# Four heads of a step in two banks instead of four, for query tiles 0 and 1 of the prompt attention of layer b

**Trace summary.** How to read it: one execution, slowest core, us unless ns; L and a number is a source line. 1 busy time by engine, 2 the same in 40 slices (tenths; PEclk the granted TensorE clock), 3 DMA queues, 4 the chain that set the end, 5 groups by cost and what they waited for, 6 DMA issues and landing times. The chain is left out here.

```text
span 1219.9 us, 20957 instructions
## 1 busy us (share of the span) xinstructions
PE 1173.0 (96%) x7934; PEld 763.1 (63%) x7934; DVE 458.9 (38%) x1193; ACT 395.7 (32%) x926; POOL 301.8 (25%) x418
## 2 busy tenths in 40 slices
PE   8999999999899999899999999999998999999998
PEld 4676676577687773455445667565557868686643
DVE  2333333000255641244222213666753363635510
ACT  4111111111366630222212324665653342434200
POOL 1666665000000000068433002554540000000000
PEclk9999999999999999999999999999999999999899
DMA  7333334486120699325678953202009757545801
GB/s 272 138 138 138 148 141 171 174 286 224 49 96 2 245 389 350 106 103 173 217 251 317 394 148 119 85 2 70 2 1 239 211 143 206 157 152 148 198 23 52
DMA packets 85885, 197.61 MB, mean 162 GB/s; under 512 B 9834, under 2 KB 37402, under 8 KB 84634
## 3 DMA queue, kind: packets, MB, share of 16 engines
q1 hardware_dynamic: 85786, 196.27, 48.1%
HBM read 185.56 MB, written 73.28 MB: 212 GB/s over the span
## 5 line engine op out<-in xcount | busy, mean ns | idle before, releaser
L466 PE MATMUL bank<-region,la_hT 128*128 128x512 f32 x640 | 284.4, 600 | 0.8 <-DMA region<-in_a_w_in 0.8
L466 PEld LDWEIGHTS bank<-region,la_hT 128*128 128x128 f32 x640 | 173.2, 275 | 94.4 <-issue 43.8
L1429 PE MATMUL bank<-region,lb_oT 128*128 128x512 f32 (+1 forms) x448 | 185.7, 569 | 0.4 <-DVE lb_oT L268 0.4
L1429 PEld LDWEIGHTS bank<-region,lb_oT 128*128 128x128 f32 x448 | 83.4, 190 | 86.9 <-issue 83.0
L1737 PE MATMUL bank<-cs_chunks_turned,region 128*128 128x252 f32 x512 | 121.8, 383 | 3.2 <-DVE cs_chunks_turned L1802 2.3
L1737 PEld LDWEIGHTS bank<-cs_chunks_turned,region 128*128 128x128 f32 x512 | 93.7, 192 | 17.2 <-DVE cs_chunks_turned L1802 4.5
L1802 DVE COPY cs_chunks_turned<-bank 64x512 f32<-64x512 f32 x64 | 43.7, 683 | 69.0 <-PE bank L1721 68.8
L1804 ACT ACTIVATE cs_chunks_turned<-bank 64x512 f32<-64x512 f32 x64 | 37.9, 593 | 95.0 <-PE bank L1721 94.8
L545 POOL TENSOR_TENSOR pa_swapped<-pa_normed,pa_tables 128x256 f32<-128x256 f32 (+1 forms) x60 | 50.1, 854 | 68.0 <-DVE pa_normed L560 68.0
L2148 POOL TENSOR_SCALAR ab_probs<-ab_probs,ab_rec,lb_gates 128x128 f32<-128x128 f32 (+3 forms) x96 | 58.0, 619 | 33.7 <-DVE ab_rec L2194 33.6
L500 ACT ACTIVATE pa_squares<-bank 128x512 f32<-128x512 f32 (+1 forms) x30 | 16.0, 533 | 150.4 <-PE bank L466 142.8
(11 more groups left out here) (345 smaller groups left out, 1784.8 us busy)
## 6 DMA issues: line engine op xcount, KB each, us to landing
region<-in_a_w_in SPq DMA_DIRECT2D x9, 2048.0 KB, 8.0
out_new_dil_s<-in_cache_dil SPq DMA_DIRECT2D x8, 2032.0 KB, 13.1
region<-in_cache_dil SPq DMA_DIRECT2D x13, 1024.0 KB, 12.8
region<-in_b_w_in SPq DMA_DIRECT2D x6, 2048.0 KB, 7.8
lb_qp<-in_cache_nsa_paged SPq DMA_DIRECT2D x32, 256.0 KB, 4.4
region<-in_cache_nsa_paged SPq DMA_DIRECT2D x32, 256.0 KB, 4.3
sb_sel_keys<-in_cache_nsa_paged SPq DMA_DIRECT2D x64, 128.0 KB, 3.4
sb_sel_values<-in_cache_nsa_paged SPq DMA_DIRECT2D x64, 128.0 KB, 4.4
```

Of the source, the lines that this page charges most:

```text
L466: ins = nc.tensor.matmul(U[u.v % 3][:, :], permuted(hT[:, k, :], u.g, u.t), W[:, u.c % 2, k, :], start=(k == 0), stop=(k == KC - 1))
L1429: ins = nc.tensor.matmul(U[u.v % 3][:, 0:n], hT[:, k, u.t * P:(u.t + 1) * P], weight_rows(u, k), start=(k == 0), stop=(k == KC - 1))
```

**Timings so far.**

| what | value |
|---|---|
| median of 3 runs (lowest, highest) | 1220.61 us (1219.66, 1222.33) |
| span of the profiled execution | 1219.9 us |
| PE busy | 1173.0 us, 96% |
| PEld, weight loads | 763.1 us, 63% |
| DVE, VectorE | 458.9 us, 38% |
| ACT, ScalarE | 395.7 us, 32% |
| POOL, GpSimd | 301.8 us, 25% |
| mean granted TensorE clock | 0.996 |

**Task.**

```python
def layer_b_prompt(x, norm_g, w_in, q_gain, k_gain, pe, w1, w2, w_out):
    pos = jnp.arange(S)
    q_c, q_r, rows, wrows, gates, z = project_b(rms_norm(x, norm_g), w_in, q_gain, k_gain, pos)
    o_c, o_s = nsa_cmp_sel(q_c, q_r, rows, pos, k_gain, pe, w1, w2)   # compressed, selected blocks
    o_w, _ = band_attention(q_r, wrows[:, :, 0], wrows[:, :, 1], WIN_B)
    y = x + nsa_output(o_c, o_s, o_w, gates, z, w_out)

def masked_attend(s, mask, v, eqn):
    s = jnp.where(mask, s, -jnp.inf)
    m = jnp.max(s, axis=-1, keepdims=True)
    ...
    e = jnp.exp(s - m)
    den = jnp.sum(e, axis=-1, keepdims=True)
    p = e / jnp.maximum(den, TINY)
    out = jnp.einsum(eqn, p.astype(v.dtype), v)
```

**Change tried.** Steps with four heads of the tiles 0 and 1 are marked `short`. Their heads 0 and 2 share one bank of scores and one bank of turns, heads 1 and 3 another. All four scores, masks and exponentials come in the first half of the round; VectorE waits for all four scores before its first mask. There are two turns with two heads each, and two copies of 2N columns instead of four of N. The second half of the round holds nothing of a short step.

```diff
@@ -1937,6 +1937,7 @@
             b.cmp, b.win, b.half = kind == 4, kind in (2, 3), kind % 2
             b.last = kind == 3 if which == 0 else b.cmp
             b.N = (b.t + 1) * P
+            b.short = not b.cmp and b.t < 2
             b.n, b.x0 = n_big, n_x
             b.free = list(last_read)
             b.m0 = n_m
@@ -1947,10 +1948,10 @@
                 n_x += 2
             else:
                 for u in range(4):
-                    last_read[u] = n_m + u + 1
+                    last_read[u % 2 if b.short else u] = n_m + u + 1
                 n_m += 4
                 n_big += 1
-                n_x += 4
+                n_x += 2 if b.short else 4
             steps.append(b)
     NY = len(steps)
     big = [b for b in steps if not b.cmp]
@@ -1980,6 +1981,16 @@
 
             return 2 * b.half + u // 2, u % 2
 
+        def score_cols(b, u):
+
+            if b.short:
+                return SC[u % 2][:, u // 2 * b.N:(u // 2 + 1) * b.N]
+            return SC[u][:, 0:b.N]
+
+        def turned(b, u):
+
+            return b.x0 + (u % 2 if b.short else u)
+
         def copied(engine, x):
 
             engine.wait_ge(s_ev[x % 2], x // 2 + 1)
@@ -1996,6 +2007,9 @@
             if not b.cmp:
                 if b.y >= 2:
                     engine.wait_ge(s_pv, b.y - 1)
+                if b.short:
+                    copy(pT[:, b.y % 2, u, 0:b.t + 1, :, :], TR[x % 2][:, 0:2 * b.N].rearrange("p (g c q) -> p c g q", g=2, q=P))
+                    return
                 copy(pT[:, b.y % 2, u % 2, 0:b.t + 1, u // 2, :], TR[x % 2][:, 0:b.N].rearrange("p (c q) -> p c q", q=P))
             elif u == 0:
                 if b.tj:
@@ -2035,15 +2049,28 @@
                                                        KC_P[part, 0, b.j, 0:NCMP_P], start=True, stop=True)
                         ins.then_inc(s_sc, 1)
                         return
-                    for u in (2 * pair, 2 * pair + 1):
+                    if b.short and pair:
+                        return
+                    for u in range(4) if b.short else (2 * pair, 2 * pair + 1):
                         g, k2 = heads(b, u)
                         part = slice(k2 * DH, (k2 + 1) * DH)
-                        if b.free[u]:
+                        if b.free[u] and (u < 2 or not b.short):
                             pe.wait_ge(s_m, b.free[u])
-                        nc.tensor.matmul(SC[u][:, 0:b.N], QP[b.j][part, 1, g, own_q], KT[part, 1 if b.win else 0, b.j, 0:b.N],
+                        nc.tensor.matmul(score_cols(b, u), QP[b.j][part, 1, g, own_q], KT[part, 1 if b.win else 0, b.j, 0:b.N],
                                          start=True, stop=True).then_inc(s_sc, 1)
 
                 def turn(b, pair):
+                    if b.short:
+                        for k2 in range(0 if pair else 2):
+                            if b.x0 + k2 >= 2:
+                                copied(pe, b.x0 + k2 - 2)
+                            pe.wait_ge(s_p, 4 * b.n + k2 + 3)
+                            for g in range(2):
+                                for c in range(b.t + 1):
+                                    at = g * b.N + c * P
+                                    ins = nc.tensor.transpose(TR[(b.x0 + k2) % 2][:, at:at + P], slots[slot(b, 2 * g + k2)][:, c * P:(c + 1) * P], ident)
+                            ins.then_inc(s_tr, 1)
+                        return
                     for u in (pair,) if b.cmp else (2 * pair, 2 * pair + 1):
                         x = b.x0 + u
                         if x >= 2:
@@ -2075,7 +2102,7 @@
                         ins.then_inc(s_pv, 1)
                         return
                     for u in (2, 3):
-                        copied(pe, b.x0 + u)
+                        copied(pe, turned(b, u))
                     if b.kind == 0 and b.tj >= 2:
                         pe.wait_ge(s_fin, b.tj - 1)
                     for c in range(b.t + 1):
@@ -2104,7 +2131,7 @@
                                              VC_P[0:NCMP_P, 0, :].rearrange("p (k d) -> p k d", k=KVH), ACT.Copy).then_inc(s_cv, 1)
 
                 def exps(b, pair):
-                    if b.cmp and pair:
+                    if (b.cmp or b.short) and pair:
                         return
                     if b.cmp:
                         act.wait_ge(s_cs, b.tj + 1)
@@ -2121,7 +2148,7 @@
                     if y == 4:
                         compressed_values()
                     for pair in range(2):
-                        if y >= 3 and (pair or not steps[y - 3].cmp):
+                        if y >= 3 and (pair or not steps[y - 3].cmp) and not (pair and steps[y - 3].short):
                             copy_out(act, steps[y - 3], 1 if steps[y - 3].cmp else 2 * pair + 1)
                         if 1 <= y <= NY:
                             exps(steps[y - 1], pair)
@@ -2172,12 +2199,14 @@
                         nc.vector.tensor_tensor(cm[:, :, 0:NCMP_P], cm[:, :, 0:NCMP_P],
                                                 cmx[:, :].unsqueeze(2).broadcast_to((P, 8, NCMP_P)), ALU.subtract).then_inc(s_cs, 1)
                         return
-                    for u in (2 * pair, 2 * pair + 1):
+                    if b.short and pair:
+                        return
+                    for u in range(4) if b.short else (2 * pair, 2 * pair + 1):
                         i = slot(b, u)
-                        dve.wait_ge(s_sc, b.m0 + u + 1)
+                        dve.wait_ge(s_sc, b.m0 + (4 if b.short else u + 1))
                         if b.n >= GROUPS:
-                            dve.wait_ge(s_tr, big[b.n - GROUPS].x0 + u + 1)
-                        nc.vector.tensor_tensor_reduce(slots[i][:, 0:b.N], SC[u][:, 0:b.N], S.const("causal")[:, (TILES - 1 - b.t) * P:],
+                            dve.wait_ge(s_tr, turned(big[b.n - GROUPS], u) + 1)
+                        nc.vector.tensor_tensor_reduce(slots[i][:, 0:b.N], score_cols(b, u), S.const("causal")[:, (TILES - 1 - b.t) * P:],
                                                        -SCALE, 3e38, ALU.add, ALU.min, low[:, i:i + 1]).then_inc(s_m, 1)
 
                 def recips(b):
@@ -2205,7 +2234,7 @@
                     if 2 <= y < NY + 2:
                         recips(steps[y - 2])
                     for pair in range(2):
-                        if 3 <= y < NY + 3 and (pair == 0 or not steps[y - 3].cmp):
+                        if 3 <= y < NY + 3 and (pair == 0 or not (steps[y - 3].cmp or steps[y - 3].short)):
                             copy_out(dve, steps[y - 3], 2 * pair)
                         if y < NY:
                             mask(steps[y], pair)
```

**After the run.** Change in run time: +0.34%.

The changed kernel took 1225.35 us (median; 1222.28 to 1230.06), the kernel before, measured beside it, 1220.56 us (1219.04 to 1224.48). The ratio is 1.0034, with a 95% interval of 1.0023 to 1.0044: slower by about 4.8 us.

The account below looks back on a forecast made before the run. TensorE was taken to set the stage's pace (158.5 of 165 us busy, full clock). Short steps lose 0.2 to 0.4 us or nothing, followers gain about 0.2 us plus relief: about -1.5 us over 16, so 1219.0 us, range 1214.0 to 1224.0.

Parts of the forecast that it names:

- the joined turns save about 0.16 us a short step: Step after a short one, layer b prompt attention: second turns (0.37 us) go, transposes join the first; about 0.16 us saved.
- the second scores filled a wait which stays: Short step: second scores (0.63 us) go, but turns still wait for copies; about 2.0 us stays, perhaps 0.1 to 0.2 more.
- the two leave a gain of about 1.5 us: Over 16 short steps and their followers in layer b's prompt attention: between -5 and +3 us, most likely about -1.5 us.
- the relief from fewer copies: In each short step's follower: two copies fewer bring relief on top of about 0.2 us gained; no separate size given.
- the stage's gain passes through to the end: After layer b's prompt attention: the next stage starts only when this one ends, so the -1.5 us or so passes through.
- The rival: VectorE's copy behind four masks stalls turns 0.3 us further in each of 16 short steps; near 1225 us; slower given 0.24.

**Why the prediction was wrong.**

The main cause of the outcome is the half of the change that puts a short step's four scores, masks and exponentials in a row. With it taken away (turns joined, scores in pairs in four banks) the kernel took 1220.68 us, 0.9991 times the time before (0.9975 to 1.0006); the whole change took 1.0034 (1.0023 to 1.0044), and 1.0041 and 1.0028 when measured again. That half alone, without the joined turns, took 1.0037 (1.0025 to 1.0049). Sharing a bank is not what costs: with a bank for each head again and the new order kept, the ratio is still 1.0027 (1.0013 to 1.0042), with a wait of its own for the third and fourth bank in it. In the whole change the loss has two parts. In the steady part of the stage (from its first to its last compressed scores) the row of scores uses up what the joined turns save there (2.3 of 2.6 us), and outside its steady part TensorE spends more time at half clock: against the first profiled execution of the kernel before, the three of the changed kernel lost 3.4 to 6.9 us more of clock, and their spans are 5.1 to 7.2 us longer. Why the clock falls more often is open.

- **That the joined turns save about 0.16 us a short step: right.** Alone they shorten the steady part of the stage (the scores of 35 of its 40 steps, 14 of them short, and the second turns of 15 short steps, all at full clock) from 140.28 to 137.70 us, 0.17 us for each second group of turns that is gone.
- **That the second scores filled a wait which stays: right in the step shown, with a reason that the prediction gave a smaller part.** The way from a large tile's last turns to the next large scores takes 2.05 us in the changed kernel without scores inside, and 2.03 us with 0.64 us of scores inside when only the turns are joined. The copy by VectorE that ends this wait starts 0.94 us after the turns instead of 0.70 us, since it stands behind four masks. This matters: in the kernel before, the copy was done 0.27 us before the next turns started (791.98 and 792.25 us), so the scores outlasted the wait; in the changed kernel the turns start 0.05 us after the copy (795.26 and 795.31 us). Had the copy not come 0.24 us later, the way would by estimate from these starts be about 0.2 us shorter. The timeline of the changed kernel, VectorE and TensorE:

```profile
793.54 0.42 DVE L2209 CUSTOM_DVE_ANT_0 ab_probs<-bank,consts 128x256 f32<-128x256 f32 x1
...
793.63 1.09 PE L2081 MATMUL bank<-consts,ab_probs 128*128 128x128 f32 x8
...
794.23 0.42 DVE L2209 CUSTOM_DVE_ANT_0 ab_probs<-bank,consts 128x256 f32<-128x256 f32 x1
794.57 0.08 DVE L2209 DVE_READ_ACCUMULATOR2_ANT ab_low<- 128x1 f32 x1
794.57 0.69 DVE L2003 COPY region<-bank 128x512 f32<-128x512 f32 x1
...
795.31 0.20 PEld L2085 LDWEIGHTS bank<-consts,ab_cmp_probs 128*128 128x128 f32 x2 [0.83 <-DVE region L2003]
```

- **That the two leave a gain of about 1.5 us: too much.** The steady part gains 0.3 us (139.97 against 140.28). On top of the joined turns the row of scores costs 2.27 us there (139.97 against 137.70), 0.16 us for each of 14 short steps, about as much as the joined turns save; the relief from fewer copies, which the prediction added to the gain, does not show. Without the joined turns it costs 4.13 us (144.41 us).
- **That the stage's gain passes through to the end, with the rest of the kernel as it was: this step failed.** It put every change outside the stage, and any change of TensorE's clock, at nothing. A gain does pass into the next stage: with the turns joined alone a group of its matmuls that started at 920.11 us before starts at 917.18 us. But in the three profiled executions of the changed kernel the steady part of the stage is no longer than before, and the 5 to 9 us more of span lie elsewhere: 1.5 to 2.1 us ahead of the stage, 1.4 to 2.1 us at its start, about 2 to 5 us behind it. At all three TensorE ran at half clock, and 8.5 to 12.0 us of clock were lost in all, where the two executions of the kernel before lost 5.1 and 4.1 us. At the start, TensorE also waits 1.1 us for the short step's masks before the next large scores; with the scores half alone, at full clock, that start took 10.81 us instead of 10.38 us, so 0.4 us of it is the order's.
- **The rival, that VectorE's copy behind four masks stalls the turns by a further 0.3 us in each of 16 short steps, had the right time (about 1225 us) and half of the mechanism.** The copy does come later, by 0.24 us in the step shown, but the steady part, where that falls, is not longer than before; that the time came out as the rival said is luck. The range ended at 1224.0 us; it had no room for a change of the clock.

What stays open: why the half-clock stretches come more often. One of them lies between about 485 and 512 us, where the two kernels run the same instructions. It was there in all four profiled executions with joined turns and scores in a row, and in none of the four others; that is a coincidence in time, not a cause that was shown. Nor is it a matter of the profiled executions alone: 20 of 38 executions of the changed kernel had a mean clock of 0.993 or less, 16 of 89 of the kernel before. The Trainium skill, page "TensorE: Matmul & The Clock Gate", Part 1, says that the gate has two levels, half and full, and that what it goes by is not reset when a kernel starts, so that the place of a change differs between executions. The traces agree on the levels (0.50 and 1.00), and the place does differ, but by more than the half microsecond that the page gives for a kernel's start: the first drop came at 486.6, 507.9 or 508.6 us, worked out from windows of 1 us. This does not tell why one kernel should be hit more often.

Nor is the clock all of it. At a mean clock of 0.996 or 0.997 the changed kernel took 1223.26 us in the median of 12 executions and the kernel before 1220.86 us in 39; at 0.993 it is 1.4 us more, at 0.990 2.1 us. A piece of that shows in the traces: behind the stage, near 1020 us, TensorE stands still for 0.29, 0.27 and 0.84 us between two halves of one group of matmuls in the three profiled executions of the changed kernel, for no reason that the profile shows, and in none of the other five (first line the changed kernel, second the kernel before). Where the rest is lost is not shown.

```profile
1020.60 0.64 PE L2493 MATMUL bank<-sb_win_values,sb_p_turned 128*32 128x128 f32 x16 [0.29 <-issue]
```

```profile
1016.53 1.06 PE L2464 MATMUL bank<-sb_win_values,sb_p_turned 128*32 128x128 f32 x32
```

**What to carry to other kernels.**

Before a group of instructions is merged into an earlier one, look at what it fills where it stands: work that runs inside a wait costs little there, and moved ahead of the wait it costs its full length (0.44 us in the step shown) if the wait stays. Here it stayed because the copy that ends it came 0.24 us later. Merge the groups that fill no wait, as the joined turns here, and leave the others. A sum over one stage holds for the kernel only if TensorE's clock stays as it was elsewhere: compare the granted clock stretch by stretch before a difference of a few tenths of a per cent is put down to the order of work.

**What the runs showed of the hardware.**

- TensorE also lost clock where its row shows it busy. In one execution of the changed kernel the stretch at half clock from 486.6 us on came amid matmuls on tiles of 32x32 and 128x32, without an idle gap:

```profile
479.64 3.70 PE L997 MATMUL bank<-la_w_out,la_hT 128*128 128x512 f32 x8
483.27 2.78 PE L980 MATMUL bank<-la_hT,sa_p_new_turned 32*32 32x512 f32 x24
485.98 1.35 PE L984 MATMUL bank<-sa_cache,sa_p_padded 128*32 128x512 f32 x8
487.26 5.06 PE L997 MATMUL bank<-la_w_out,la_hT 128*128 128x512 f32 x8
```

  The group at 487.26 took 5.06 us, where the one at 479.64 took 3.70 us. In the two other profiled executions of this kernel the first drop, at 507.9 and 508.6 us, came right after waits of 1.3 and 0.4 us; the kernel before has the same two waits (1.31 and 0.44 us) and kept the full clock.
- The wait for all four scores belongs to the shared bank: with a bank for each head TensorE's wait for masks at the stage's start fell from 1.11 to 0.29 us. The Trainium skill, page "PSUM — Partial Sum Buffer", section "PSUM bank collisions raise a hardware error", says that two engines must not be in one bank and quadrant at once, even at different columns; no run here shows it.
